# A hybrid attention/SSM layer with a 32-expert MoE: collecting expert rows by rank, and the final norm by tile

**Profile.** How to read it: one execution, slowest core, us unless ns; L and a number is a source line. 1 busy time by engine, 2 the same in 40 slices (tenths; PEclk the granted TensorE clock), 3 DMA queues, 4 the chain that set the end, 5 groups by cost and what they waited for, 6 DMA issues and landing times.

```text
span 2183.0 us, 27151 instructions
## 1 busy us (share of the span) xinstructions
PE 2064.9 (95%) x9469; PEld 1650.1 (76%) x9564; DVE 1563.9 (72%) x1481; ACT 1270.6 (58%) x1312; POOL 316.5 (15%) x215
## 2 busy tenths in 40 slices
PE   6999999999999999879999999999999999999991
PEld 5888887777777788767777777777777777777771
DVE  5233335466766645359898999989999999999985
ACT  4334343355555542327777777777777777777761
POOL 0000000030320200001121212121212121212113
PEclk9999999899999999879999999999999999999995
DMA  7222222212220472429999999999999999999985
GB/s 233 86 78 69 75 94 92 98 58 83 72 78 29 149 265 97 147 94 355 361 359 353 357 359 359 357 355 344 360 369 351 357 349 367 361 363 367 361 312 198
DMA packets 236969, 522.45 MB, mean 239 GB/s; under 512 B 16663, under 2 KB 28239, under 8 KB 236848
## 3 DMA queue, kind: packets, MB, share of 16 engines
q1 hardware_dynamic: 222864, 489.60, 63.1%
q0 software_dynamic: 12944, 29.38, 3.6%
q10 hardware_dynamic: 1104, 2.69, 0.4%
HBM read 508.41 MB, written 30.51 MB: 247 GB/s over the span
## 4 chain that ended last, share of the span: by engine, by line
PE 66%; DVE 10%; DMA 10%; issue 8%; ACT 5%; POOL 1%; another core or an unknown queue 0%; SPq 0%; DVEq 0%; POOLq 0%; ACTq 0%
PE bank L573 19%; PE bank L575 18%; PE bank L574 18%; DMA raw<-in_w_dram 8%; DVE wlo L562 5%; ACT whi L557 3%; DVE arena L1035 1%; PE bank L1336 1%; PE bank L1475 1%; PE bank L1448 1%; PE bank L1995 1%; PE bank L1969 1%; PE bank L1305 1%; PE bank L1322 1%; POOL raw L1630 1%
## 5 line engine op out<-in xcount | busy, mean ns | idle before, releaser
L562 DVE TENSOR_TENSOR wlo<-raw,whi 128x2048 fp32r<-128x2048 f32 x444 | 1015.8, 2295 | 230.1 <-ACT whi L557 226.4
L557 ACT ACTIVATE whi<-raw 128x2048 fp32r<-128x2048 f32 x444 | 848.7, 1915 | 210.6 <-DMA raw<-in_w_dram 101.9
L573 PE MATMUL bank<-whi,t_hi 128*128 128x512 f32 x1312 | 530.0, 404 | 16.3 <-DVE t_lo L1866 11.6
L575 PE MATMUL bank<-whi,t_lo 128*128 128x512 f32 x1312 | 513.2, 391 | 0.0
L574 PE MATMUL bank<-wlo,t_hi 128*128 128x512 f32 x1312 | 513.0, 391 | 0.0
L573 PEld LDWEIGHTS bank<-whi,t_hi 128*128 128x128 f32 x1312 | 255.2, 195 | 80.3 <-issue 28.1
L575 PEld LDWEIGHTS bank<-whi,t_lo 128*128 128x128 f32 x1312 | 255.0, 194 | 50.6
L574 PEld LDWEIGHTS bank<-wlo,t_hi 128*128 128x128 f32 x1312 | 255.4, 195 | 47.3 <-issue 1.0
L573 PE MATMUL bank<-t_hi,whi 128*128 128x512 f32 x608 | 245.7, 404 | 2.7 <-DVE t_lo L941 2.3
L575 PE MATMUL bank<-t_hi,wlo 128*128 128x512 f32 x608 | 239.7, 394 | 0.0
L574 PE MATMUL bank<-t_lo,whi 128*128 128x512 f32 x608 | 239.4, 394 | 0.0
(11 more groups left out here) (266 smaller groups left out, 2082.5 us busy)
## 6 DMA issues: line engine op xcount, KB each, us to landing
raw<-in_w_dram SPq DMA_DIRECT2D x384, 1024.0 KB, 7.1
raw<-in_w_in_dram SPq DMA_DIRECT2D x42, 1024.0 KB, 5.1
raw<-in_w_branch_ssm_dram SPq DMA_DIRECT2D x8, 1024.0 KB, 12.6
raw<-in_w_in_dram SPq DMA_DIRECT2D x8, 512.0 KB, 5.3
yt_d<-arena SPq DMA_DIRECT2D x16, 256.0 KB, 2.2
arena<-yt_d SPq DMA_DIRECT2D x4, 1024.0 KB, 9.8
arena<-gate_d SPq DMA_DIRECT2D x2, 2048.0 KB, 10.2
raw<-in_w_out_dram SPq DMA_DIRECT2D x4, 1024.0 KB, 5.2
```

What stands on the lines that cost most here:

```text
L557: nc.scalar.activation(whi[:, g.slot], raw[:, g.slot], ACT.Copy).then_inc(hi_done, 1)
L562: nc.vector.tensor_tensor(wlo[:, g.slot], raw[:, g.slot], whi[:, g.slot].bitcast(F32), ALU.subtract).then_inc(lo_done, 1)
L573: nc.tensor.matmul(ps, a_hi, b_hi, start=start, stop=False)
L575: return nc.tensor.matmul(ps, a_lo, b_hi, start=False, stop=stop)
```

**Timings so far.**

| | before |
|---|---|
| median of 3 runs | 2181.18 us |
| the profiled execution: its time / its span | 2184.79 us / 2183.0 us |
| PE busy over the span | 2064.9 us (95%) |
| DVE busy | 1563.9 us (72%) |
| ACT busy | 1270.6 us (58%) |
| POOL busy | 316.5 us (15%) |
| HBM read / written | 508.41 MB / 30.51 MB |
| chain of waits: PE / DVE / DMA | 66% / 10% / 10% |

**Task.**

```python
def rmsnorm(x, w):
    xf = x.astype(jnp.float32)
    y = xf * lax.rsqrt(jnp.mean(xf * xf, axis=-1, keepdims=True) + EPS)
    return (y * w.astype(jnp.float32)).astype(x.dtype)

def moe_ffn(h, router_w, router_b, w1, b1, w2, b2):
    ...
    top_val, top_idx = lax.top_k(logits, TOP_K)
    weights = jax.nn.softmax(top_val, axis=-1)
    ...
    def expert_block(args):
        xb, e = args
        hid = xb @ w1[e] + b1[e]
        return clamped_swiglu(hid) @ w2[e] + b2[e]
    ...
    y = ybuf[dest] * sw[:, None].astype(ybuf.dtype)
    out = jax.ops.segment_sum(y, stok, num_segments=t_n)

# reference(): x is the residual after the mixer
x = x + moe_ffn(h, router_w[l], router_b[l], w1[l], b1[l], w2[l], b2[l])
return rmsnorm(x, norm_final)
```

**Patch.** Each token's four assignments are put in order of expert number (`place`), and their addresses and weights are permuted to match, in routing code on VectorE. The rows of rank k then need only the experts up to 28 + k to be stored. Ranks 0 to 2 are gathered and added inside the last expert's steps 1 to 3, rank 3 behind it. The gathers go to four own buffers (`part`). The last two scatters take their row numbers from the table without a copy. y_d is filled once with a constant (8 MB written) in the mixer. The final norm is done tile by tile, with the scale and epsilon inside ScalarE's Sqrt, and one small Sqrt ahead.

```diff
...
+            def fill_rows(q):
+
+                sp.dma_start(y_d[SEQ * q:SEQ * q + SEQ].rearrange("(p a) (b c) -> p (a b) c", p=P, b=2),
+                             bc(cst[:], [(0, 2 * TT), (1, C_END)])).then_inc(y_filled, 16)
...
+                if i > 3:
+                    fill_rows(i - 4)
...
+                rows_at = idx_y
+                if isinstance(e, int) and isinstance(passes, int):
+                    rows_at = row_of[:, passes, e:e + 1]
                 pool.wait_ge(y_copied, n)
-                nc.gpsimd.tensor_copy(idx_y, row_of[:, passes, bass.ds(e, 1)])
-                pool.drain()
-                pool.indirect_dma_start(y_d, bass.IndirectOffsetOnAxis(idx_y, 0), ysb, None, bounds_check=SEQ * TOPK - 1,
-                                        oob_is_err=False).then_inc(y_saved, 16)
+                if rows_at is idx_y:
+                    nc.gpsimd.tensor_copy(idx_y, row_of[:, passes, bass.ds(e, 1)])
+                    pool.drain()
+                pool.indirect_dma_start(y_d, bass.IndirectOffsetOnAxis(rows_at, 0), ysb, None,
+                                        bounds_check=SEQ * TOPK - 1, oob_is_err=False).then_inc(y_saved, 16)
 
             def run(passes):
                 gather(passes, 0, not later(passes))
@@ -1620,16 +1641,23 @@
                 with pool.Fori(2, NE) as e:
                     gather(passes, e, False)
                     scatter(passes, e, passes * NE + e)
-                for e in range(NE, NE + 2):
-                    scatter(passes, e, passes * NE + e)
-
-                pool.wait_ge(y_saved, (passes * NE + NE + 1) * 16)
-                for j in range(TT * TOPK):
-                    if j >= 8:
-                        pool.wait_ge(comb_used, passes * TT * TOPK + j - 7)
-                    pool.indirect_dma_start(raw[:, (j % 8) // 2, 1024 * (j % 2):1024 * (j % 2) + 1024], None, y_d,
-                                            bass.IndirectOffsetOnAxis(slot_i[:, j:j + 1], 0))\
-                        .then_inc(comb_in[j % 8], 16)
+                def collect(k):
+
+                    pool.wait_ge(y_saved, (passes * NE + NE - TOPK + k + 2) * 16)
+                    for t in range(TT):
+                        j = TT * k + t
+                        if j >= TT or later(passes):
+                            pool.wait_ge(comb_used, passes * TT * TOPK + j - TT + 1)
+                        pool.indirect_dma_start(part[t], None, y_d, bass.IndirectOffsetOnAxis(slot_i[:, j:j + 1], 0))\
+                            .then_inc(comb_in[t], 16)
+
+                pool.wait_ge(ranked_set, 1)
+                collect(0)
+                scatter(passes, NE, passes * NE + NE)
+                collect(1)
+                collect(2)
+                scatter(passes, NE + 1, passes * NE + NE + 1)
+                collect(3)
 
             over_passes(pool, run)
...
+            act.wait_ge(ranked_set, 1)
+            nc.scalar.activation(rstd2[:, 0:1], eps_col, ACT.Sqrt).then_inc(root_done, 1)
+            act.wait_ge(root_done, 1)
             for t in range(TT):
-                act.wait_ge(comb_used, TOPK * (t + 1))
+                act.wait_ge(comb_used, TT * (TOPK - 1) + t + 1)
                 nc.scalar.activation(bank[:, 2 * t:2 * t + 2].rearrange("p a b -> p (a b)"), resid[:, t], ACT.Square,
                                      accum_out=ss2[:, t:t + 1]).then_inc(sq_done, 1)
-            act.wait_ge(rms_ready, 3)
-            nc.scalar.activation(rstd2, ss2, ACT.Sqrt).then_inc(rms_ready, 1)
+                act.wait_ge(sq_done, TT + t + 1)
+                nc.scalar.activation(rstd2[:, t:t + 1], ss2[:, t:t + 1], ACT.Sqrt, scale=1.0 / D, bias=eps_col)\
+                    .then_inc(root_done, 1)
 
...
+            link(nc.vector.tensor_tensor(above, bc(ixf, [(TOPK, TT), (1, TOPK), (0, TOPK)]),
+                                         bc(ixf, [(TOPK, TT), (0, TOPK), (1, TOPK)]), ALU.is_gt))
+            link(nc.vector.tensor_reduce(place, above, AX.X, ALU.add))
+            link(nc.vector.tensor_tensor(at_place, bc(place, [(0, TOPK), (1, TT * TOPK)]),
+                                         bc(iota, [(1, TOPK), (0, TT * TOPK)]), ALU.is_equal))
+            link(nc.vector.tensor_tensor(above, bc(addr, [(0, TOPK), (1, TT * TOPK)]), at_place, ALU.mult))
+            link(nc.vector.tensor_reduce(place, above, AX.X, ALU.add))
+            nc.vector.tensor_copy(slot_i, place)
+            link(nc.vector.tensor_tensor(wk_at, bc(wk_by_rank, [(TT * TOPK, NPASS), (0, TOPK), (1, TT * TOPK)]),
+                                         bc(at_place, [(0, NPASS), (TT * TOPK, TOPK), (1, TT * TOPK)]), ALU.mult))
+            link(nc.vector.tensor_reduce(wk_pass, wk_at, AX.X, ALU.add))
+            nc.vector.memset(eps_col, EPS).then_inc(ranked_set, 1)
...
+            def collected(passes, k):
+
+                for t in range(TT):
+                    j = TT * k + t
+                    dve.wait_ge(comb_in[t], (passes * TOPK + k + 1) * 16)
+                    if j >= TT or later(passes):
+                        dve.wait_ge(comb_used, passes * TT * TOPK + j - TT + 1)
+                    nc.vector.scalar_tensor_tensor(out=resid[:, t], in0=part[t], scalar=wk_pass[:, passes, j:j + 1],
+                                                   in1=resid[:, t], op0=ALU.mult, op1=ALU.add).then_inc(comb_used, 1)
...
+                    if last and c:
+                        collected(passes, c - 1)
 
                 expert_loop(dve, body, passes)
-
-                for j in range(TT * TOPK):
-                    t = j // TOPK
-                    done = passes * TT * TOPK + j
-                    dve.wait_ge(comb_in[j % 8], (passes * 2 + j // 8 + 1) * 16)
-                    if j or later(passes):
-                        dve.wait_ge(comb_used, done)
-                    nc.vector.scalar_tensor_tensor(
-                        out=resid[:, t], in0=raw[:, (j % 8) // 2, 1024 * (j % 2):1024 * (j % 2) + 1024],
-                        scalar=wk_pass[:, passes, j:j + 1], in1=resid[:, t], op0=ALU.mult, op1=ALU.add)\
-                        .then_inc(comb_used, 1)
+                collected(passes, TOPK - 1)
 
             over_passes(dve, run)
-            dve.wait_ge(sq_done, 2 * TT)
-            nc.vector.tensor_scalar(ss2, ss2, 1.0 / D, EPS, ALU.mult, ALU.add).then_inc(rms_ready, 1)
-            dve.wait_ge(rms_ready, 4)
-            link(nc.vector.reciprocal(rstd2, rstd2))
             dve.wait_ge(fin_in, 16)
             for t in range(TT):
+                dve.wait_ge(root_done, t + 2)
+                link(nc.vector.reciprocal(rstd2[:, t:t + 1], rstd2[:, t:t + 1]))
                 nc.vector.scalar_tensor_tensor(out=resid[:, t], in0=resid[:, t], scalar=rstd2[:, t:t + 1],
                                                in1=wfin, op0=ALU.mult, op1=ALU.mult).then_inc(out_ready, 1)
```

More of the change, by code:

```diff
@@ L127, in build @@
         ss, rstd, ss2, rstd2, wsum, wrec, longest = [keep(4) for _ in range(7)]
+        eps_col = keep(1)
         table = keep(NPASS, NE, dt=I32)
@@ L150, in build @@
         addr = route(TT * TOPK)
+        place = route(TT * TOPK)
+        wk_by_rank = route(NPASS, TT * TOPK)
+        spare = hotr.rearrange("p a b -> p (a b)")
+        above = spare[:, 0:64].rearrange("p (a b) -> p a b", b=TOPK)
+        at_place = spare[:, 64:128].rearrange("p (a b) -> p a b", b=TT * TOPK)
+        wk_at = spare[:, 128:384].rearrange("p (a b) -> p a b", b=TOPK)
         per_expert = h2[0:NE, 2, 0:P]
@@ L163, in build @@
         wfin = expert(D)
+        part = [expert(D) for _ in range(TT)]
         h2_d = dram("h2_d", (SEQ, D))
@@ L187, in build @@
         y_done, y_copied, y_saved = sem("y_done"), sem("y_copied"), sem("y_saved")
-        comb_in = [sem(f"comb_in{i}") for i in range(8)]
+        comb_in = [sem(f"comb_in{i}") for i in range(TT)]
         comb_used = sem("comb_used")
@@ L193, in build @@
         dve_own = sem("dve_own")
+        ranked_set, root_done, y_filled = sem("ranked_set"), sem("root_done"), sem("y_filled")
         one3_set, xg_clear, counts_out = sem("one3_set"), sem("xg_clear"), sem("counts_out")
@@ L1591, in _ @@
             pool.wait_ge(bias_saved, 16)
+            pool.wait_ge(y_filled, 16 * TOPK)
             def gather(passes, e, first):
@@ L1834, in _ @@
             link(nc.vector.tensor_reduce(addr, hotr, AX.X, ALU.add))
-            nc.vector.tensor_tensor(slot_i, addr, rk[:, 2], ALU.add)
+            link(nc.vector.tensor_tensor(addr, addr, rk[:, 2], ALU.add))
             for b in range(NPASS):
-                link(nc.vector.scalar_tensor_tensor(out=wk_pass[:, b], in0=rk[:, 1], scalar=float(b),
+                link(nc.vector.scalar_tensor_tensor(out=wk_by_rank[:, b], in0=rk[:, 1], scalar=float(b),
                                                     in1=wk.rearrange("p t k -> p (t k)"), op0=ALU.is_equal,
```

**Outcome.** New time over old: 0.9952, so close to no change.

| | before | after |
|---|---|---|
| median of 20 runs | 2185.02 us | 2174.43 us |
| ratio after to before, 95% interval | | 0.9952 [0.994, 0.9964] |
| span of the profiled execution | 2183.0 us | 2174.3 us |

The account below looks back on a forecast made before the run. Until its last expert the kernel was taken as held by TensorE and the weight stream together, then by a 45.6 us tail without overlap. 25 - 9 - 4 - 1 = 11 us less gave 2170 us, range 2161 to 2178.

Parts of the forecast that it names:

- Twelve gathers and adds off the tail: Behind the last expert: four adds follow the last scatter, 24.6 us for sixteen becomes about 5.5, about 19 us less.
- The scatter without its index copy: Behind the last expert: the last scatter, without its index copy, lands about 1.1 us sooner.
- The norm by tile: Final norm: only the last tile's square, root, reciprocal and scale follow the adds, about 3 us for 7.9, counted as 5.
- Rank-0 and rank-1 adds push the last output: Last expert, VectorE: adds ahead of the last chunk's gate and the last low part delay the last output about 9 us.
- The rank-0 gathers beside the weight stream: Beside the weight stream that fills the DMA: 2 MB of gathers take 5.9 us at 358 GB/s, 4 us charged.
- A lower clock in TensorE's last products: TensorE's last products: a possibly lower clock was charged 1 us.
- Nothing for the fill and for the routing additions: Routing additions fall into VectorE's idle time, the 8 MB fill into a mixer with mostly idle DMA: no cost.
- The rival that the fill would be exposed: Mixer: fill queued ahead of panel loads, exposed in full, 23 us, giving 2193 us; chance of slower by over 0.3%: 0.06.
- The table load ahead of time: Final norm: the table load of 1.28 us is done ahead of the last tile's square, root, reciprocal and scale.

**Why the time came out as it did.**

Main cause: twelve of the sixteen gathers and adds no longer stand behind the last expert. First add to end of last add fell from 24.6 to 6.4 us. With these twelve put back behind the last scatter, and the fill, the routing, the direct row numbers and the norm by tile kept, the kernel took 2183.1 us against 2184.5 for the kernel before, run beside it, ratio 1.0001 [0.9984, 1.0017]; the changed kernel has 0.9952 [0.994, 0.9964]. Against 19.9 us gained behind the last output, 11.2 us are given back ahead of it, which leaves 8.7 us between the profiles and 10.6 us between the medians.

The prediction said 2170 us, 11 us less, as 25 gained and 14 given back; 2174.43 us came out, 10.6 us less than the median of before in the same 20 runs. The 2170 us were counted from 2181.18 us, the median of three runs; twenty runs of before gave 2185.02, which is 3.8 of the 4.4 us by which the time lies above the forecast. The balance came true with both sides too large: between the profiles 19.9 us were gained and 11.2 given back. That 11 and 10.6 us lie so close is in part luck, since the two errors cancel in part. Term by term:

- Twelve gathers and adds off the tail, 19 us: right, 18.1 measured; the four that are left take 6.4 us and not 5.5.
- The scatter without its index copy 1.1 us sooner: missed. From the end of the copy of the last output to the scatter's start, 1.14 us became 0.81, so 0.3 us: in the changed kernel 0.8 us still pass before the scatter starts.
- The norm by tile, 5 us: this is the step that failed most. The prediction let only the last tile's square, root, reciprocal and scale follow the last add, 3 us in place of 7.9 (7.8 by its own two times). But VectorE makes all four adds first and then all four scales: 4 x 1.4 us stand behind the last add, whose own square and root are hidden in them, 6.0 us in all. With the old norm put back the stretch took 7.8 us, so the norm by tile is worth 1.8 us. The program order that the prediction applied to the last expert it forgot in the norm.
- Rank-0 and rank-1 adds push the last output by 9 us: right in kind, 7.5 us measured up to VectorE's last low part of weights, which TensorE's last products need. With these adds moved behind that low part it came 7.2 us behind the last expert's turned chunk 2 (the last but one piece of its gated activations), as before, against 14.7 us with the change. The mechanism has a second half that the prediction named only for the length of the adds: with only one of the 1024 columns added it still took 12.3 us, since the adds of rank 1 then wait 5.7 us for gathers that may start only when the adds of rank 0 have freed the buffers.
- The rank-0 gathers beside the weight stream, 4 us charged: mechanism right, size too large: at the last expert's turned chunk 2 the changed kernel is 2.6 us behind the kernel before, four other kernels with these gathers in that place 1.2 to 2.4 us, and a kernel without any gather ahead of that chunk 0.7 us, so that one trace of each does not give the cost more closely. With these gathers issued one scatter later the slowest weight load fell from 13.7 to 7.3 us, and the stretch from the start of expert 29's scatter work on GpSimd to the copy of expert 30's output from 38.8 to 35.1 us, 35.3 in the kernel before. The Trainium skill, "DMA: Bandwidth & Descriptors", section "Queues, rings and completion order", says that each DMA engine takes turns, packet by packet, between the queues that have work. By that rule a software gather takes bandwidth from a weight load that was issued first; the landing times agree: median 7.7 and slowest 8.1 us before, 9.6 and 13.7 us after the change.
- A lower clock in TensorE's last products, 1 us: 1.6 us more from the last low part to the copy of the last output, but not shown to be the change's doing (last section).
- Nothing for the fill and for the routing additions: right. In a stretch of the mixer the DMA share rose from 0.21 to 0.34 with TensorE busy 100 of 100 us in both, and the first expert's rows came 0.3 us later, which the lag of 0.4 us that VectorE had ahead of the added routing operations explains. The rival that the fill would be exposed (23 us) did not occur.
- The table load ahead of time: right. Before, it stood between the last square and the root; after, it starts 1 us behind the copy of the last output, beside the scatter, and no second one comes between squares and roots. The Trainium skill, "ScalarE: Activation LUTs", section "What ACT_TABLE_LOAD costs", gives about 1283 ns for one, and the traces have 1.28 us.

**What to carry to other kernels.**

Work that is taken from a tail is put into some engine's program order, and it is paid there if the next thing on that engine feeds the bottleneck: look for the place where the engine sits idle, behind the last instruction that others wait for, before counting the gain. Here that place gave less than it promised: with the adds moved there the end came 1.5 us sooner than in the changed kernel, and with eight buffers as well 3.2 us sooner, each by one trace, and their whole times (ratios 0.9961 and 0.9946 for 0.9952) do not tell them from it. A consumer that has to wait for its own gather can block its engine as long as a slow one does (6.5 us for the four waiting adds of rank 1 on one column, 4.8 us for the four long ones), so the number of buffers decides together with the place: with the adds behind the last low part, eight buffers took 20.9 us from the last output to the last add and four took 24.7. And a loop that is split by tile on one engine gained only 1.8 us while the engine that ends last still did all its adds and then all its scales; adds and scales in turn, tile by tile, were not tried.

**What the runs showed of the hardware.**

TensorE's last products ran at different clocks from kernel to kernel, also where nothing in the order ahead of them differed. TensorE's timeline of after:

```profile
2138.87 0.39 PE L591 MATMUL bank<-whi,u_lo 128*128 128x512 f32 x1
2143.51 0.47 PE L589 MATMUL bank<-whi,u_hi 128*128 128x512 f32 x1 [4.25 <-DVE wlo L578]
...
2145.48 0.63 PE L589 MATMUL bank<-whi,u_hi 128*128 128x512 f32 x1
2145.91 0.63 PE L590 MATMUL bank<-wlo,u_hi 128*128 128x512 f32 x1
```

From the fifth product on they start every 0.43 us in place of 0.23: the lower of the two clock levels (1.2 for 2.4 GHz), after an idle time of 4.25 us and one of 6.2 us before that. From the start of the last low part to the copy of the last output this gives 7.5 us for 5.9. But two kernels that have their first twelve adds behind that low part, and so not these long idle times, gave both values. The windows over the last products, for the one with four buffers for gathered rows, and for that with eight:

```profile
2134.00:2140.00 6.00, 3.67 (x16) 2.29 (x14) 6.00 (x5) 0.37 (x1) 1.72 (x2) 1.00 0.04 7
```

```profile
2131.00:2139.00 8.00, 5.38 (x16) 3.46 (x14) 8.00 (x6) 0.66 (x1) 0.00 (x0) 0.79 0.02 4
```

The granted clock is 1.00 in the one and 0.79 in the other, at 5.9 and 7.5 us; the kernel with all gathers and adds behind the last scatter also had 7.5 us. And with the instructions of this stretch as in the changed kernel, the kernel with the old norm had 8.7 us and the one with the rank-0 gathers one scatter later 8.2 us. With one trace of each kernel it stays open how much of the 1.6 us belongs to the change.

GpSimd's gathers also differ in how long they keep GpSimd itself. Its timeline of after, and two lines of VectorE's:

```profile
2084.47 2.22 POOL L1651 DMA_INDIRECT arena<-y_d,arena  x1 [0.30 <-issue]
2087.00 0.94 POOL L1651 DMA_INDIRECT arena<-y_d,arena  x1 [0.30 <-issue]
...
2132.80 2.45 POOL L1651 DMA_INDIRECT arena<-y_d,arena  x1 [0.30 <-issue]
```

```profile
2083.58 2.28 DVE L578 TENSOR_TENSOR wlo<-raw,whi 128x2048 fp32r<-128x2048 f32 x1
...
2132.15 2.28 DVE L578 TENSOR_TENSOR wlo<-raw,whi 128x2048 fp32r<-128x2048 f32 x1
```

The same instruction takes 0.94 to 0.96 us behind the last scatter. The long ones begin while VectorE makes a low part of weights, and they end 0.8 us behind its end: 2086.69 behind 2085.86, and 2135.25 behind 2134.43. From 1980 us on, in the traces of before, of after and of six variants of it, 73 gathers and scatters begin inside such a low part, and all 73 end 0.81 to 0.93 us behind its end; VectorE's instruction keeps its 2.3 us. A full DMA is not the reason. In the kernel with eight buffers a gather took 0.95 us with no low part beside it while the DMA was full (share 1.03, 408 GB/s from 2122 to 2124 us); from its timeline:

```profile
2122.32 0.95 POOL L1650 DMA_INDIRECT t_hi<-y_d,arena  x1 [0.30 <-issue]
```

Beside VectorE's adds gathers took 0.94 to 2.05 us, with no such fixed end.
